# Experts, norm and second attention in one block, with the norm by token halves

### Which function is being tuned?

```python
def layer_norm(x, g, b):
    ...
    return ((xf - mu) * lax.rsqrt(var + NORM_EPS) * g + b)

def dilated_mixer(x, w_in, w_o, rel_bias):
    proj = (x @ w_in).reshape(bsz, seq, len(B_GROUPS), 3, B_HEADS, B_HEAD_DIM)
    ... # per group: softmax(q k + bias) v and its log-sum
    o = jnp.einsum('bsgh,bsghe->bshe', wts, jnp.stack(outs, axis=2))
    return o.reshape(bsz, seq, B_HEADS * B_HEAD_DIM) @ w_o

    for layer in range(DEPTH):
        mix = dsa_mixer(...) if kind == 0 else dilated_mixer(...)
        h = layer_norm(DN_ALPHA * h + mix, ln_g[layer, 0], ln_b[layer, 0])
        ff = moe(h, ...)
        h = layer_norm(DN_ALPHA * h + ff, ln_g[layer, 1], ln_b[layer, 1])
```

### What does the change do?

The experts of layer 0, the norm behind them and the second attention become parts of one block, one after the other on each engine; so do the experts of layer 1 and the last norm. The norm goes by token halves: each starts when the last combine of its own half has been issued (`y_ready`). Transposes take the centred `h`, and ScalarE applies gain and offset to the transposed columns, per partition, from `ln_cols`; `h` itself gets gain and offset later, in the second attention's VectorE program. The first head pair projects its values first, the transposes of the second half inside the first value piece, and all three products are reordered. The gate and up product of the experts awaits its gathered columns in two parts. The last norm's gain rows are loaded during the experts. Routing's VectorE steps share one semaphore. (The old `norm`, its opening and closing lines and what is unchanged are left out.)

```diff
+        ln_cols = sb("ln_cols", [P, 2, KC])
...
+        def run(made, old, *parts):
+            with nc.Block() as block:
+                @block.sync
+                def _(sp):
+                    for part in parts:
+                        part.sp(sp)
...
+            FIRST = (6, 7, 0, 1, 2, 3, 4, 5)
+            def order(n):
+                return FIRST if n == 0 else ORDER
+            def used(n, part):
+                return PP * n + 1 + max(order(n).index(i) for i in range(PP) if min(i // 3, 2) == part)
...
-                            sp.wait_ge(pr_done, PP * ((q - 4) // 3) + USED[(q - 4) % 3])
+                            sp.wait_ge(pr_done, used((q - 4) // 3, (q - 4) % 3))
...
                         if j == 1:
+                            sp.wait_ge(gained, TC)
...
-                    def piece(n, i):
+                    def piece(n, i, turned=None):
...
-                        for step, (w, x) in enumerate(((w_hi[:, part, :], xTh), (w_hi[:, part, :], xTl), (low, xTh))):
+                        for step, (w, x) in enumerate(((w_hi[:, part, :], xTh), (low, xTh), (w_hi[:, part, :], xTl))):
+                            if n == 0 and i >= 6:
+                                pe.wait_ge(xl_in if step == 2 else xh_in, 2 * (i - 5))
+                                if step == 2 and turned:
+                                    turned()
...
-                    for i in range(7):
-                        piece(0, i)
+                    for i in order(0):
+                        piece(0, i, turn_rest(pe) if i == 6 else None)
                     logits(0, 0)
-                    piece(0, 7)
                     logits(0, 1)
...
-                    for i in range(4):
+                    for i in (6, 7, 0, 1, 2, 3):
                         evac(0, i)
...
                     split(1, 1)
-                    evac(0, 6)
                     exps(0, 0)
...
                     split(0, 1)
+                    gain(dve)
                     split(1, 0)
                     chain(0, 0)
...
+        class Closing:
...
+            def sp(self, sp):
+                if not self.final:
+                    sp.wait_ge(self.y_ready, TC)
+                    self.load_rows(sp)
+                    return
...
+            def residual(self, dve, a):
+                dve.wait_ge(self.y_ready, a + 1)
+                for n in range(2):
+                    sums = self.next_step(dve.scalar_tensor_tensor(... psum[:, 2 * a + n, :] ...))
+                for n in range(2):
+                    dve.wait_ge(self.step, sums - 1 + n)
+                    stats = self.next_step(dve.bn_stats(ln_stats[:, a, n, :], h[:, a, n * 512:n * 512 + 512]))
+                dve.wait_ge(self.step, stats)
+                mean = self.next_step(dve.bn_aggr(ln_mv[:, a, :], ln_stats[:, a, :, :]))
+                dve.wait_ge(self.step, mean)
+                dve.tensor_scalar(ln_rstd[:, a:a + 1], ln_mv[:, a, 1:2], NORM_EPS, None, ALU.add).then_inc(self.eps_done, 1)
+
+            def center(self, dve, a):
+                dve.wait_ge(self.sq_done, a + 1)
+                root = self.next_step(dve.reciprocal(ln_rstd[:, a:a + 1], ln_rstd[:, a:a + 1]))
+                dve.wait_ge(self.step, root)
+                dve.tensor_scalar(h[:, a, :], h[:, a, :], ln_mv[:, a, 0:1], ln_rstd[:, a:a + 1], ALU.subtract, ALU.mult)\
+                   .then_inc(self.cn_done, 1)
+
+            def gain(self, dve, a):
+                dve.wait_ge(self.ln_in, 32)
+                dve.wait_ge(self.cn_done, a + 1)
+                if not self.final:
+                    dve.wait_ge(self.tr_done, 2 * a + 2)
+                gained = self.next_step(dve.tensor_tensor(h[:, a, :], h[:, a, :], self.gb[:, 0, :], ALU.mult))
+                dve.wait_ge(self.step, gained)
+                dve.tensor_tensor(h[:, a, :], h[:, a, :], self.gb[:, 1, :], ALU.add).then_inc(self.ln_done, 1)
...
+            def dve(self, dve):
+                self.residual(dve, 0)
+                self.center(dve, 0)
+                if self.final:
+                    self.gain(dve, 0)
+                    self.residual(dve, 1)
+                    self.center(dve, 1)
+                    self.gain(dve, 1)
+                else:
+                    self.residual(dve, 1)
+                    self.columns_low(dve, 0)
+                    self.center(dve, 1)
+                    self.columns_low(dve, 1)
+
+            def act(self, act):
+                if self.act_first:
+                    self.act_first(act)
+                for a in range(TC):
+                    act.wait_ge(self.eps_done, a + 1)
+                    act.activation(ln_rstd[:, a:a + 1], ln_rstd[:, a:a + 1], ACT.Sqrt).then_inc(self.sq_done, 1)
+                    for q in range(0 if self.final else 2):
+                        act.wait_ge(self.tr_done, 2 * a + q + 1)
+                        for k in range(4):
+                            at = 4 * q + k
+                            act.activation(self.xF[:, at, a * P:a * P + P], psum[:, 4 + 2 * a + q, k * P:k * P + P], ACT.Identity,
+                                           scale=ln_cols[:, 0, at:at + 1], bias=ln_cols[:, 1, at:at + 1]).then_inc(self.xf_done, 1)
+                        act.wait_ge(self.xf_done, 4 * (2 * a + q + 1))
+                        act.activation(xTh[...], self.xF[...], ACT.Copy).then_inc(self.xh_done, 1)
...
+            def pe(self, pe):
+                if not self.final:
+                    self.turn(pe, 0)
...
                         def gate_up(p, ks):
                             if ks[0] == 0:
-                                pe.wait_ge(sm["x_act"], 2 * p.quad + 2)
-                                pe.wait_ge(sm["x_dve"], 2 * p.quad + 2)
+                                pe.wait_ge(sm["x_act"], 2 * p.quad + 1)
+                                pe.wait_ge(sm["x_dve"], 2 * p.quad + 1)
...
+                                if k == 4:
+                                    pe.wait_ge(sm["x_act"], 2 * p.quad + 2)
+                                    pe.wait_ge(sm["x_dve"], 2 * p.quad + 2)
...
+                                if final and m == 1:
+                                    last.then_inc(y_ready, 1)
...
+            run(made, old, first, between, second)
...
+            def rows_in(sp, gate_up_done, taken):
+                sp.wait_ge(gate_up_done, 60)
+                end.load_rows(sp)
+            final = experts_parts(new, 1, gate_in[1], gate_stored[1], gates_d[1], end.y_ready, load_after=rows_in)
+            run(made, old, final, end)
```

More of the change, by code:

```diff
@@ L84, in build @@
         slot_no = sb("slot_no", [P, SLOTS])
-        most_tokens = sb("most_tokens", [1, 1], mybir.dt.int32)
+        most_tokens = [sb(f"most_tokens{l}", [1, 1], mybir.dt.int32) for l in range(DEPTH)]
+        ln_cols = sb("ln_cols", [P, 2, KC])
+        ln_stats = sb("ln_stats", [P, TC, 2, 6])
+        ln_mv = sb("ln_mv", [P, TC, 2])
+        ln_rstd = sb("ln_rstd", [P, TC])
         raw_at = (nc.sbuf_base + 31) // 32 * 32
@@ L118, in bias_tile, with _ @@
                            [[1, P], [REL_HEADS * LINE, nt], [LINE, 2], [1, n]])
+        def run(made, old, *parts):
[4 more added lines that the diff above has]
+                        part.sp(sp)
+                @block.gpsimd
+                def _(pool):
+                    clear_spent(pool, old)
+                    for part in parts:
+                        part.pool(pool)
+                @block.tensor
+                def _(pe):
+                    for part in parts:
+                        part.pe(pe)
+                @block.scalar
+                def _(act):
+                    for part in parts:
+                        part.act(act)
+                @block.vector
+                def _(dve):
+                    for part in parts:
+                        part.dve(dve)
+            spent[:] = made
         def attention(*args, **kw):
@@ L373, in _, with attention_b_parts @@
                                           oT_up[:, 2 * u:2 * u + 2, :].bitcast(F32), ALU.subtract).then_inc(oT_lower, 1)
[L378 to L385, removed]
-            tag, G, PP, PAIRS = "b_", len(B_GROUPS), 8, STEPS
-            USED = (3, 6, 8)
+        def attention_b_parts(sem, ar, far, part_slot, load_part, load_bias_to, bias_in, upper, lower, part_low,
+                              w_hi, w_hi_at, part_split, wo_view, l, xh_in, xl_in, turn_rest, gain, gained):
+            tag, G, PP, PAIRS = "b_", len(B_GROUPS), 8, STEPS
+            ORDER = (0, 1, 2, 3, 4, 5, 6, 7)
+            FIRST = (6, 7, 0, 1, 2, 3, 4, 5)
[3 more added lines that the diff above has]
+                return PP * n + 1 + max(order(n).index(i) for i in range(PP) if min(i // 3, 2) == part)
             scale = B_HD ** -0.5
@@ L434, in score_at, with sp @@
                 return 512 * 2 if c == 0 else 512 * 3 + 256
-            with nc.Block() as block:
-                @block.sync
-                def _(sp):
+            class Parts:
+                @staticmethod
```

(188 more changed lines are left out.)

32 lines of the change are left out of this document (15 added, 17 removed).

### What did one profiled run look like?

The page is one execution under the profiler, slowest core; times in us unless marked ns, Lnnn a source line. Parts: engine busy times, 40 slices in busy tenths (PEclk is TensorE's granted clock), DMA queues, the critical chain, the costliest instruction groups (busy, mean ns, idle before and its releaser), DMA issues. The chain is left out here.

```text
span 1629.8 us, 21150 instructions
## 1 busy us (share of the span) xinstructions
PE 1534.8 (94%) x8724; PEld 943.2 (58%) x8724; DVE 517.6 (32%) x869; ACT 450.9 (28%) x867; POOL 16.0 (1%) x21
## 2 busy tenths in 40 slices
PE   8887979999999999995999999989999999999995
PEld 6776744445455454443899999855454454544542
DVE  2655461112111111116455565461111121111213
ACT  3344321212112121124454455421112121121211
POOL 0110000000000000000000000000000000000000
PEclk8898979999999999998999999999999999999998
DMA  6254395999999999992977774476999999999971
GB/s 224 86 197 190 107 384 226 393 403 398 407 402 400 416 386 417 405 377 77 275 191 166 180 189 109 173 318 241 401 394 404 404 394 415 403 396 404 405 315 52
DMA packets 85615, 494.15 MB, mean 303 GB/s; under 512 B 9003, under 2 KB 25963, under 8 KB 30988
## 3 DMA queue, kind: packets, MB, share of 16 engines
q1 hardware_dynamic: 85516, 492.74, 79.5%
HBM read 491.56 MB, written 1.15 MB: 302 GB/s over the span
## 5 line engine op out<-in xcount | busy, mean ns | idle before, releaser
L1443 PE MATMUL psum<-ring,m_X 128*64 128x512 f32 x2048 | 466.6, 597 | 9.0 <-issue 9.0
L1443 PEld LDWEIGHTS psum<-ring,m_X 128*64 128x64 f32 x2048 | 142.8, 137 | 232.9 <-issue 225.4
L1464 PE MATMUL psum<-ring,m_s_s_hid 128*64 128x512 f32 x1024 | 230.7, 592 | 0.9 <-ACT m_s_s_hid L1272 0.9
L1338 DVE SCALAR_TENSOR_TENSOR m_s_s_act<-m_s_s_sig,m_s_slot_gate,psum 128x256 f32<-128x256 f32 x64 | 30.8, 481 | 500.9 <-ACT m_s_s_sig L1261 500.9
L1464 PEld LDWEIGHTS psum<-ring,m_s_s_hid 128*64 128x64 f32 x1024 | 73.2, 137 | 146.6 <-issue 145.2
L1348 DVE TENSOR_TENSOR m_s_y_lo<-psum,m_s_y_hi 128x512 fp32r<-128x512 f32 x128 | 88.6, 692 | 159.8 <-ACT m_s_y_hi L1280 159.8
L1280 ACT ACTIVATE m_s_y_hi<-psum 128x512 fp32r<-128x512 f32 x128 | 76.4, 597 | 156.8 <-PE psum L1464 156.8
L1417 PE MATMUL psum<-m_s_pick,xh 128*128 128x256 f32 x512 | 104.2, 285 | 6.9 <-DVE m_s_pick L1328 6.9
L1472 PE MATMUL psum<-m_s_y_hi,m_s_pickT 128*128 128x512 f32 x256 | 108.1, 422 | 1.8 <-DVE m_s_y_lo L1348 1.8
L1417 PE MATMUL psum<-m_s_pick,xl 128*128 128x256 f32 x512 | 103.2, 283 | 0.0
L1472 PE MATMUL psum<-m_s_y_lo,m_s_pickT 128*128 128x512 f32 x256 | 100.8, 394 | 0.0
(11 more groups left out here) (254 smaller groups left out, 1725.4 us busy)
## 6 DMA issues: line engine op xcount, KB each, us to landing
ring<-in_moe_w_gate SPq DMA_DIRECT2D x128, 1024.0 KB, 12.5
ring<-in_moe_w_up SPq DMA_DIRECT2D x128, 1024.0 KB, 14.8
ring<-in_moe_w_down SPq DMA_DIRECT2D x128, 1024.0 KB, 8.3
raw<-in_b_w_in_parts SPq DMA_DIRECT2D x24, 1536.0 KB, 10.7
raw<-in_a_w_q SPq DMA_DIRECT2D x8, 1024.0 KB, 5.2
a_wo<-in_a_w_o SPq DMA_DIRECT2D x8, 1024.0 KB, 7.2
b_bias<-bias_lines SPq DMA_DIRECT2D x16, 384.0 KB, 10.2
b_wo<-in_b_w_o SPq DMA_DIRECT2D x4, 1024.0 KB, 18.1
```

The lines of the kernel that those rows point to most:

```text
L1338: dve.scalar_tensor_tensor(out=av[:, :], in0=sig[:, :], scalar=gsl[:, p.b:p.b + 1], in1=psum[:, 4 + p.b, D_EXPERT:], op0=ALU.mult, op1=ALU ...
L1443: last = pe.matmul(psum[half(x), 4 + p.b, :].rearrange("p (i f) -> p i f", i=2), X[:, p.qb, k, 2 * p.b + x, :], ring[:, at:at + 2, k * D_E ...
L1464: last = pe.matmul(psum[half(x), 6 + m, :], hid[:, j, half(x)], down_weights(p.slot, x, j, m), start=(j == 0), stop=(j == 1))
```

### What were the times without the change?

| | |
|---|---|
| median of three runs | 1627.0 us |
| profiled execution, its own time | 1631.59 us |
| its span | 1629.8 us |
| granted TensorE clock, mean | 0.972 |
| TensorE matmul busy | 1534.8 us, 94% |
| VectorE busy | 517.6 us, 32% |
| ScalarE busy | 450.9 us, 28% |
| DMA, mean | 303 GB/s |

### What was expected?

TensorE was taken to bound the kernel nearly everywhere, standing still where the change acts. The terms 6 - 1 + 1 + 1.5 gave 7.5 us, perhaps 1 more from earlier buffers: 1618.5 us, range 1611 to 1625.

### What happened to the run time?

Faster: a run takes 1.2% less time than it did.

The changed kernel takes 1610.8 us (median of four runs, 1605.2 to 1613.1) against 1629.8 us before on the same chip: a ratio of 0.9882, 95% interval 0.9862 to 0.9902, or 19 us less. The forecast was 8.5 us less, 1618.5 us against the 1627.0 of the runs before: 7.5 as the sum of its terms, and perhaps 1 from earlier buffers. (Gains are given by the ratio with its interval; by the medians they can differ by some 1 us.)

The account below looks back on a forecast made before the run.

Parts of the forecast that it names:

- earlier buffers: No place in the kernel given: perhaps 1 us gained on top of the sum of 7.5 us.
- the split column wait: In the experts: awaiting gathered columns in two parts is worth nothing, since no row shows TensorE waiting there.
- the one visible gap of 19 us: From the first expert stage's last combine (752.64 us) to the first projection (772.03): 19.4 us, about 4 us of it transposes.
- The start of the norm: Norm behind the first expert stage: without the barrier VectorE begins near 754, not 755.61, still having to leave the expert branch.
- The value pieces in the gap: Second attention's start: one value piece done, second begun where the first began before; 4.8 to 7.5 us gained, say 6.
- What followed: Second attention: second half's logits wait for first scores, 1 us lost; biases load earlier, TensorE waits less, 1 us gained.
- The merged semaphores: In the routing stage: worth nothing, since no row shows TensorE waiting there.
- The last norm: At the end: VectorE starts earlier than 1614.68, the 0.58 us gain-row wait goes, halves add gaps; 1.5 us gained.
- The slower side that was named: Second attention: sixteen ScalarE copies and early gain delay first scores and weights over 15 us; 1636 us, slower chance 0.07.

### Why the time fell by 19 us and not by 8.5

The main cause of the gain is the wait for gathered columns in two parts, which the prediction had put at nothing. TensorE's gate and up products, which had stood until VectorE had copied all gathered columns of a group of four experts, now start when the first half is there. Done alone on the kernel before, and only for the columns that VectorE copies, this brings 15.5 us (interval 12.9 to 18.2); undone alone on the changed kernel, it leaves 1622.2 us in place of 1610.8. Both expert stages fall from 511.8 us to 504.7 and 504.6 with the whole change, and with this wait alone undone they are back at 511.8 and 512.0.

**The step that failed** read: the split column wait is worth nothing, since no row shows TensorE waiting there. A row did. The gate and up products had 9.0 us of idle time ahead of them, in 32 waits, put down to "issue", which the page explains as time in which the engine waited for nothing that the profile shows. The timeline of one of them shows VectorE's copy of the second columns ending at 530.02 us and the product starting at 530.12. This wait cost 0.43 us, more than the 0.28 us shown as idle, and the 14.4 us of both expert stages are 0.45 us for each of the 32: the product then started 0.68 us behind the small product before it, now 0.25. The rest of the cost was lost overlap between the two, counted as busy time, which fell by 2.7 us for the same 2708 matmuls in each expert stage. For a kernel whose TensorE is busy 94% of the time, 32 equal gaps in its largest group were the place to look; a sum over the one visible gap of 19 us was not enough.

The Trainium skill, page "Perfetto Trace Analysis", section "Optimization Strategy", says to take the gaps of the most-contended engine and to identify the semaphore and the instruction that will update it, with the source code at hand. This case's trace agrees: the gaps of 0.28 us had no name in the profile, and the two waits in the source together with the end of VectorE's copy gave it.

**The other terms, together, came out near the forecast**: 7.5 us as their sum, with the 1 us from earlier buffers 8.5, and 7.3 us measured with the column wait put back (4.7 to 10.1). That they come so close is in part luck: in the trace of the changed kernel they make 4.9 us, as the stage from the norm to the end of the second attention falls by 3.2 us and the last by 1.7. Term by term:

- The start of the norm. VectorE was expected 1.4 us behind the last combine, because it would still have to leave the expert branch. It started 0.43 us before the combine's end. With the barriers behind the two expert stages put back into the changed kernel it started 2.81 us behind. So the late start belonged to the block's end, not to the branch of VectorE.
- The value pieces in the gap. The columns of the first half came 9.3 us behind the last combine (10.7 predicted) and those of the second half 19.3 us (18 to 20 predicted). But up to the first logits the gain is 3.8 us: 42.8 us from the last combine (742.96 to 785.75) against 46.6 us, which is 752.65 to 794.91 and the 4.36 us of the value piece that came behind them. The forecast had 4.8 to 7.5 here, and took 6 into the sum; that does not follow from its own figures. One value piece of 4.4 us done, and the second begun between 1.0 us before and 1.0 us behind the start of the first piece before, give 3.4 to 5.4 us, and the 3.8 lie in there. The second half was held up on TensorE too: its centred values were ready at 753.80, and their transposes, queued behind two value products, began at 757.29. From 746.78 to 757 us the granted clock was 0.50, the lower of its two levels (1.2 GHz), after TensorE had stood for 3.83 us and with a second stand of 3.55 us in it; the first eight value products took 2.90 us, against 1.65 at 1.00.
- What followed. The second logits waited 1.27 us for the first scores (1 predicted), the wait of 2.07 us for late weights went altogether (1 predicted), and 1.5 us were given back over the next two head pairs, in the second of which ScalarE waited 4.53 us for a weight part; that was not forecast. The sum is 3.8 - 1.3 + 2.1 - 1.5, about 3.1 us, against 3.2 us by the windows. Between the kernel before and the changed one with the whole column wait the same stage falls by 5.4 us (317.18 to 311.82), so a single profile places this term only within some 2 us. That earlier buffers bring a further 1 us shows in no run by itself.
- The merged semaphores in the routing stage, put at nothing with the column wait, were worth nothing: at the same granted clock of 0.89 that stage of layer 1 took 30.26 us before and 30.27 after.
- The last norm. 1.5 us predicted, 1.7 us measured: an earlier start of 3.2 us and a wait of 0.6 us less, and some 2 us back because each half waits through its own statistics and root.
- The slower side that was named, 16 small copies on ScalarE and the gain ahead of VectorE's splits holding up the first scores, did not come: the copies took 1.5 us for each four, and the scores started at 787.22, 0.1 us behind the end of the logits, on a VectorE that had been idle for 1.15 us.

What remains open is the share of the single block in the time. With its barriers put back, the trace is 3.0 us longer at the norm and second attention and 3.2 us at the last norm; the timed runs are 1 to 3 us longer in all, with intervals that overlap.

### What carries over to other kernels?

On the engine that bounds a kernel, add up small equal gaps over all their repetitions before looking at large single ones, and do not take idle time without a named releaser for time without a wait: read from the source which semaphores stand ahead of the instruction, and compare its start with the ends of the instructions that raise them. Where a product over several chunks awaits all of its operand at the start, wait for the first chunks there and for the rest just ahead of their use; here one changed wait and one added were worth more (15.5 us) than the whole rearrangement of blocks, norm and order around them (7.3 us).

### What did the runs show of the hardware?

The routing stage of layer 1, with the same products in all kernels, took 30.1 to 30.3 us at a granted clock of 0.89 in three profiles, and 26.9 us at 0.99 to 1.00 in two. In all five TensorE had been busy without a gap at a granted clock of 1.00, its level of 2.4 GHz, then stood for 1.28 or 1.29 us and, behind eight transposes, for 0.82 us. The sixteen score products that followed took 1.97 us where the clock stayed and 3.2 to 3.7 us where it fell. Such a chance of 3.3 us is as large as several of the terms that the prediction weighed.

A wait shown as 0.28 us of idle time cost TensorE 0.43 us: the product behind it started 0.68 us behind the start of the small one, which is counted as 0.40 us long, and without the wait 0.25 us behind it, so that the two overlap by 0.15 us.

The end of a block behind the expert branch showed as a late start of VectorE: at both norms 2.75 to 2.96 us behind the end of the last combine in the kernel before, and 2.81 and 2.83 us in the changed one with the two barriers put back, against 0.42 and 0.43 us before that end without them.
